# ScalarE makes the first one-hots of every second unit of the second dense tile, not of every fourth

**Profiler page.** The page is one execution under the profiler, slowest core; times in us unless marked ns, Lnnn a source line. Parts: engine busy times, 40 slices in busy tenths (PEclk is TensorE's granted clock), DMA queues, the critical chain, the costliest instruction groups (busy, mean ns, idle before and its releaser), DMA issues. The chain is left out here.

```text
span 4537.4 us, 54669 instructions
## 1 busy us (share of the span) xinstructions
PE 4105.6 (90%) x19746; PEld 2574.9 (57%) x19746; DVE 3241.8 (71%) x6875; ACT 897.7 (20%) x2283; POOL 1920.5 (42%) x1822
## 2 busy tenths in 40 slices
PE   8989879999969999999979897999988799999998
PEld 3357656544446666666644674655444566666665
DVE  6946565999987886666640566669998869766667
ACT  2112352222540000000010224411234300000000
POOL 0002230766735455444510122236666355544545
PEclk9989879999999999999989897899999999999999
DMA  8710012999989999999941000159999899999998
GB/s 314 245 44 3 22 38 73 359 407 344 369 311 405 408 408 408 407 408 408 405 161 43 7 2 21 38 196 397 383 350 358 333 408 408 403 408 408 408 408 350
DMA packets 390307, 1279.01 MB, mean 282 GB/s; under 512 B 39692, under 2 KB 79492, under 8 KB 387222
## 3 DMA queue, kind: packets, MB, share of 16 engines
q0 software_dynamic: 221184, 805.40, 45.6%
q1 hardware_dynamic: 168856, 470.12, 27.4%
HBM read 1233.77 MB, written 38.99 MB: 281 GB/s over the span
## 5 line engine op out<-in xcount | busy, mean ns | idle before, releaser
L1929 POOL DMA_INDIRECT z<-in_peer_u,experts x706 | 736.0, 1042 | 654.1 <-DVE state L2358 435.2
L1929 POOL DMA_INDIRECT z<-in_peer_v,experts x674 | 767.8, 1139 | 543.0 <-DVE w L2381 371.9
L2277 PE MATMUL ps<-hT,z 128*128 128x256 f32 x4096 | 927.7, 380 | 6.9 <-DMA z<-in_peer_ut 6.4
L2277 PEld LDWEIGHTS ps<-hT,z 128*128 128x128 f32 x4096 | 778.9, 190 | 221.2 <-issue 127.0
L2381 DVE SCALAR_TENSOR_TENSOR w<-z,state,w 128x1024 f32<-128x1024 f32 x452 | 579.6, 1282 | 235.7 <-DMA z<-in_peer_v,experts 229.3
L2358 DVE CUSTOM_DVE_ANT_0 z<-z,o 128x1024 f32<-128x1024 f32 x468 | 569.5, 1223 | 239.8 <-DMA z<-in_peer_u,experts 238.4
L2287 PE MATMUL ps<-w,o 128*128 128x512 f32 x1360 | 615.8, 595 | 24.0 <-DVE o L2416 15.0
L2066 ACT ACTIVATE o<-ps 128x256 f32<-128x256 f32 x256 | 98.5, 385 | 1711.5 <-PE ps L2277 1711.5
L2287 PEld LDWEIGHTS ps<-w,o 128*128 128x128 f32 x1360 | 254.3, 190 | 293.2 <-issue 258.1
L2298 PE MATMUL ps<-z,o 128*128 128x512 f32 x880 | 397.0, 598 | 18.6 <-ACT o L2081 13.9
L2287 PE MATMUL ps<-z,o 128*128 128x512 f32 x688 | 327.5, 621 | 63.3 <-DVE o L2416 55.2
(11 more groups left out here) (472 smaller groups left out, 5651.0 us busy)
## 6 DMA issues: line engine op xcount, KB each, us to landing
z<-in_peer_ut SPq DMA_DIRECT2D x256, 512.0 KB, 11.3
w<-in_peer_v SPq DMA_DIRECT2D x170, 512.0 KB, 10.7
z<-in_peer_v SPq DMA_DIRECT2D x86, 512.0 KB, 11.1
gate<-in_w_mod SPq DMA_DIRECT2D x80, 512.0 KB, 4.6
w<-in_w_in SPq DMA_DIRECT2D x10, 2048.0 KB, 10.3
dense_gates<-z SPq DMA_DIRECT2D x8, 2048.0 KB, 9.3
dense_gates<-w SPq DMA_DIRECT2D x8, 2048.0 KB, 9.6
w<-dense_gates SPq DMA_DIRECT2D x16, 1024.0 KB, 19.4
```

The source lines that it names most:

```text
L1929: eng.indirect_dma_start(slot, None, at_layer_rows(table), bass.IndirectOffsetOnAxis(ap=m.experts[:, i % 2, k:k + 1], axis=0)).then_inc(lo ...
L2277: mm = eng.matmul(to[:, 0:NT], m.table_u[b % TABLE_U][:, c, :], m.hT[:, c, D0:TOK], start=(c == 0), stop=(c == KC - 1))
```

**Old kernel.**

| | before |
|---|---|
| time, median of 3 runs | 4543.86 us (4542.57 to 4546.77) |
| time of the profiled execution | 4539.33 us |
| its span | 4537.4 us |
| TensorE busy | 4105.6 us, 90% |
| VectorE busy | 3241.8 us, 71% |
| GpSimd busy | 1920.5 us, 42% |
| ScalarE busy | 897.7 us, 20% |
| DMA over the span | 282 GB/s mean |

**Task.**

```python
def peer_ffn(h, p):
    ...
        idx = jnp.take_along_axis(cand_idx, pos, axis=-1)
        g = jax.nn.softmax(best, axis=-1).astype(x.dtype)
        act = jax.nn.gelu(jnp.einsum('nhkd,nd->nhk', U[idx], x))
        return jnp.einsum('nhk,nhkd->nd', g * act, V[idx])
```

**Modification.** Units are numbered n = 0 to 31 for the first dense tile and 32 to 63 for the second. One function says which of them have their first one-hots made by ScalarE, and the other engines' waits follow from it. In the second tile it now names sixteen units in place of eight, in each of the two layers; the eight units 34, 38, ... 62 go from VectorE to ScalarE. Nothing else differs.

```diff
 def made_by_scalar(n):
 
-    return n % 2 == 0 if n < SUBS else n % 4 == 0
+    return n % 2 == 0
```

**Predicted.** The prediction took a loop between engines, none of them full, to bound the second tile's build. Six legs of 1.65 us, 9.9 us a layer, about 20 us for both, on 4543.9 us gave 4564 us, between 4552 and 4576.

**Outcome.** Run time went up by 0.67%.

The changed kernel takes 4574.57 us (median of four runs, 4568.87 to 4577.2), beside 4543.8 us of the kernel before on the same chip: a ratio of 1.0067, 95% interval 1.0055 to 1.0079, so slower by 30.8 us. The profiled execution took 4575.78 us, its span is 4573.8 us.

A forecast was written before the change was run, and what follows sets the result against it.

The forecast's parts named there:

- the direction: Whole kernel: slower by over 0.2%, chance 0.80; within 0.2% 0.16, faster by over 0.2% 0.04.
- the range: Time of the whole kernel: between 4552 and 4576 us, around the predicted 4564 us.
- VectorE: Build of the second tile's gates: no engine full; four instructions leave VectorE in eight units, but the loop doesn't await it.
- The sum of the forecast: Six legs of 1.65 us, 9.9 us a layer, about 20 us for both, added to 4543.9 us: 4564 us.
- The leg: Second tile's build, copy to copy: 4.76 us replaces 3.11 us, 1.65 us more for every four units.
- The clock: TensorE idles longer in each loop; if it fell to its lower clock, somewhat more time, without a size.
- Where the build is left: At the store of chunk 6, full after unit 23; six legs count, all eight would give 4570 us.
- Nothing given back: Behind the build, DMA engines and the ring of rows were full already, so none of about 20 us is recovered.
- The rival: First gates' 10.03 us wait hangs on transfers not starting later, swallows 9.9 us a layer: 4544 us; within 0.2%, chance 0.16.

**Why the forecast had the direction and the range, and was a third short.**

**The main cause.** The gates of a dense tile are built in 32 units of four tokens, and eight units fill a chunk that is stored. The change makes the kernel 30.8 us slower because it closes a loop between ScalarE and TensorE over every pair of units of the second dense tile: ScalarE copies unit b, only then makes the one-hots of unit b + 2, TensorE waits for these, and ScalarE waits for the product. At TensorE's higher clock that takes 4.75 us, where a pair whose even unit VectorE served took 2.98 to 3.48 us; and in the loop TensorE often fell to its lower clock, which made many pairs 5.66 us. With one more buffer, so that ScalarE works four units ahead and the same instructions no longer form that loop, a pair takes 3.81 us and the kernel 4539.27 us, no slower than before (4541.31 us on that chip; ratio 0.9992, 0.9983 to 1.0002). So it is not ScalarE's added work that costs, but where it stands in the loop. And what VectorE was spared gained nothing, because the pairs then waited for this loop and not for VectorE.

**VectorE (wrong).** The forecast held that no engine is full in this stretch, and that the loop doesn't wait for VectorE. But in the build of layer 0 before the change VectorE was busy for 64.11 of 67.00 us, 96%, and TensorE's waits in the pairs that VectorE served ended at its second one-hots (timeline, layer 0):

```profile
1311.48 1.13 PE L2262 MATMUL ps<-w,z 128*128 128x128 f32 x8 [0.96 <-DVE z L2406]
1313.11 1.13 PE L2262 MATMUL ps<-w,z 128*128 128x128 f32 x8 [0.50 <-DVE z L2406]
```

The chain of waits of layer 1, from 3505 us to the store of chunk 6, held 19.1 us of VectorE, 16.8 us of ScalarE and 13.9 us of TensorE; here is a piece of it:

```profile
3518.18 1.12 DVE w L2403 x4
3519.29 0.60 DVE z L2406
...
3521.52 1.14 DVE z L2358
...
3527.29 0.40 DVE z L2406
```

These are VectorE's first one-hots (L2403), its second one-hots (L2406) and a dot product of the other work (L2358), one behind the other. The sum of the forecast doesn't suffer from it, as it took the pairs' lengths as they were measured. But the reason was another: the change relieved a full engine and put its work where it lengthens a loop. With the loop opened ScalarE is the full one, 60.90 of 64.00 us, so the most that the move gained there was a build 1.9 us shorter.

**The leg (right).** A leg is the time from ScalarE's copy of one even unit to its copy of the next. The forecast put legs of 4.76 us in the place of legs of 3.11 us, six of which lie ahead of the copy of unit 23, which fills chunk 6: 9.9 us a layer. In the run in which TensorE was kept busy with matmuls of no use, so that its clock stayed up, unit 23 was copied 9.7 us later than before the change.

**The clock (the step that failed).** The forecast took the legs at the higher clock and left the lower one as "somewhat more" without a price. In the changed kernel many legs take 5.66 us, with 16 matmuls in 3.50 us where they took 2.02, and the granted clock in the build of layer 0 fell from 0.92 to 0.70, a mixture of 2.4 and 1.2 GHz. Ahead of each pair TensorE now idles for ScalarE's Relu, 2.73 us after a pair at the higher clock and 1.91 to 2.30 us after one at the lower clock or a mixture; before the change it idled 1.9 to 2.4 us ahead of every second pair, and at most 1.1 us ahead of the units between. Matmuls of no use that filled part of it, down to 1.77 us, brought the clock to 0.96 and the legs to 4.75 us, and took 30.8 us of slowdown down to 15.8 us: the clock is worth about 15 us, half of the whole, with the two intervals about 8 us either way. The Trainium skill, in "TensorE: Matmul & The Clock Gate", Part 1 ("The HAM clock gate"), says that "the default state is throttled, and activity releases the throttle". The run with the added matmuls agrees, with its 0.96 where the changed kernel has 0.70.

**Where the build is left (in part wrong).** The forecast held that the chain leaves the build at the store of chunk 6, full after 24 of the 32 units, and that the last two of the eight moved units cost nothing. In the changed kernel the chain of waits goes through the store of the last chunk, 15.65 us, and the loads that SyncE issues behind it. What comes out at the end is nearer to that store than to the first gates: in the whole change a layer's share of the slowdown is 15.4 us, the load behind the last store is 16.6 us later (layer 0), the first gates 12.5 us; with TensorE kept busy these are 7.9, 8.8 and 4.2 us. That is read from traces; no run took that store away, and with the loop opened the chain leaves there too, at no cost. The price is small: with the last two units moved alone the kernel took 4.6 us more by the medians (1.8 by the ratio, -2.3 to +5.9), not told from nothing, and with the first six alone 26.3 us.

**Nothing given back (nearly right).** Of the delay a little came back: the last store of layer 0 landed sooner, 15.65 us from issue to the next load where it was 17.48. DMA moved 379 GB/s then where it had moved 400, about 6.0 MB in place of 7.0 by these numbers, so less stood beside the store; that this is the reason is not shown. In the run with the clock kept up, where the last unit came 12.1 us later, the load behind the store came only 8.8 us later, and the loop by itself cost 15.8 us (10.0 to 21.8), where the forecast's sum was 20 us.

**The rival.** The forecast named as the way to no slowdown that the wait of 10.03 us for the first gates swallows the delay. That wait did fall, to 4.70 us, and the first gates came 11.4 us later in layer 0 while the build ended about 20 us later. But the loads behind the last store were late all the same, and the time rose.

So the loop and the direction held, VectorE's part did not, and the size held only because the range reached to 4576 us, 1.4 us above what was measured, which is luck: in the place of the sum of 20 us stood a loop worth about 16 us and a clock worth about 15 us, which the sum had left out.

**What to carry to other kernels.**

To move work from a full engine to an idle one, look at its place in the loop of waits, not at the busy shares alone: lay out one leg from the timeline before and after, copy to copy, and if the engine that takes the work over is already in the loop, give it a buffer more, so that it can work ahead. The Trainium skill says in "Perfetto Trace Analysis", section "Optimization Strategy", that the same gap repeating for a stretch, on the engine that should be saturated, can mean that there are not enough buffers for the next tile. Here it was ScalarE's wait of 0.83 to 1.75 us ahead of its first copy of nearly every pair; one more buffer, with ScalarE's order changed to use it, closed that gap and took the leg from 4.75 us and more to 3.81 us. And a leg that lets TensorE idle longer should be priced at its lower clock as well: here the clock was about half of the bill.

**What had not been expected of the hardware.**

The clock fell and rose from leg to leg inside a steady loop. TensorE's bursts in the build of layer 0 after the change (start, us, then the idle time ahead in brackets):

```profile
1315.81 2.02 PE L2262 MATMUL ps<-w,z 128*128 128x128 f32 x16 [1.91 <-ACT w L2033]
1320.56 3.45 PE L2262 MATMUL ps<-w,z 128*128 128x128 f32 x16 [2.73 <-ACT w L2033]
1325.92 2.02 PE L2262 MATMUL ps<-w,z 128*128 128x128 f32 x16 [1.91 <-ACT w L2033]
1330.67 3.34 PE L2262 MATMUL ps<-w,z 128*128 128x128 f32 x16 [2.73 <-ACT w L2033]
1335.92 2.02 PE L2262 MATMUL ps<-w,z 128*128 128x128 f32 x16 [1.91 <-ACT w L2033]
```

A burst at the higher clock ends sooner and so leaves TensorE idle for longer, 2.73 us, since ScalarE's part of the leg is the same; the burst after it was a slow one in each of the three places of this layer where that happened. The granted clock is 1.00 over the burst at 1315.81 us and 0.55 over the one at 1320.56 us. The slow bursts shown leave 1.91 us, and the one after them was fast here, slow in other places. The clock also differed between executions: in the profiled one of the kernel with the last two units moved alone it was 0.84 in the first 54 us of the build of layer 0, where the kernel before, which builds these units in the same way, has 0.91. In the kernel with the opened loop the same 16 matmuls followed each other every 3.81 us with 1.73 to 1.76 us of idle time, and stayed at 2.08 us each.
